# Residual rows seeded into PSUM for the down projections of an FFN

### What does this kernel compute?

```python
D_MODEL, D_FF, DEPTH = 1024, 2816, 2
for l in range(DEPTH):
    x = x + 0.5 * swiglu(rmsnorm(x, norm_ffn1[l]), w_ffn1_gate[l], w_ffn1_up[l], w_ffn1_down[l])
    x = x + mixer(rmsnorm(x, norm_mix[l]), ...)      # gated linear attention || band attention, then W_out
    x = x + 0.5 * swiglu(rmsnorm(x, norm_ffn2[l]), w_ffn2_gate[l], w_ffn2_up[l], w_ffn2_down[l])
y = rmsnorm(x, final_norm)

def swiglu(h, wg, wu, wd):
    return (jax.nn.silu(h @ wg) * (h @ wu)) @ wd
```

### What does the change do?

The products of the down units are accumulated onto x itself: ScalarE copies the tile of x into the unit's PSUM banks (`seed_unit`), the first matmul no longer clears the banks, and ScalarE copies the finished sum back to x (`take_unit`). The factors 0.5 and S go onto the up half of the hidden rows on VectorE: one more tensor_tensor of 128x1088 per pair of blocks, and the multiply of gate by up becomes a scalar_tensor_tensor with 0.5. VectorE's two operations per unit go away. The waits of TensorE for a free bank become waits for a seed, or for x's sum. The helper functions and the waits that only follow from this are cut here.

```diff
+def x_left(f, g, n):
+    layer, no = divmod(f, 2)
+    return layer * X_SUMS + no * (DOWN_UNITS + KT) + g * KT + n + 1
+
+def seed(f, g, n):
+    return (f * len(GROUPS) + g) * KT + n + 1
...
             def down(f, g):   # TensorE
...
                         if lo == 0:
                             pe.wait_ge(lo_ready, U + s + 3)
+                            pe.wait_ge(seeded, seed(f, g, s))
...
-                            mm = k_products(s, k, hh, hl, k == 0, k == tiles - 1, side[s])
+                            mm = k_products(s, k, hh, hl, k == 0, k == tiles - 1, side[s], onto=True)
...
                 for n in range(2, KT):
-                    products(U + n, n % 3, tiles, hh, hl, out=side[n % 2])
+                    products(U + n, n % 3, tiles, hh, hl, out=side[n % 2], ready=(seeded, seed(f, g, n)), onto=True)
...
             def block(b, begins, after):   # ScalarE
...
                 copy_out(b, "s2", part[:, 0, 1, :])
+                if after is None:
+                    f = b // BLOCKS
+                    g = [2 * i1 - 1 for _, i1 in GROUPS].index(b % BLOCKS)
+                    act.wait_ge(quad_made, 2 * (b - 1) + 2)
+                    for n in range(2):
+                        seed_unit(f, g, n)
...
+            def seed_unit(f, g, n):
+                m = down_order(f)[n]
+                if n > 1:
+                    act.wait_ge(x_summed, x_left(f, g, n - 2))
+                elif g:
+                    act.wait_ge(x_summed, x_left(f, g - 1, n))
+                elif f % 2 == 0 and f:
+                    act.wait_ge(x_summed, x_left(f, 0, 0) - 1)
+                act.activation(pair(n % 2, sides(f, g)[0]), two(x[:, m, :]), ACT.Copy).then_inc(seeded, 1)
+
+            def take_unit(f, g, n):
+                act.wait_ge(unit_done, down_unit(f, g, n) + 3)
+                act.activation(two(x[:, down_order(f)[n], :]), pair(n % 2, sides(f, g)[0]), ACT.Copy).then_inc(x_summed, 1)
...
             def down(f, g):   # ScalarE
...
                 for n in range(KT):
+                    take_unit(f, g, n)
                     if n < KT - 3:
                         split_hi(U + n + 3, n % 3, columns, U + n)
-                    elif last and no == 0 and n >= KT - 2:
+                    if n < KT - 2:
+                        seed_unit(f, g, n + 2)
+                    if last and no == 0 and n >= KT - 2:
                         split_hi(U + n + 2, n % 2, KT * P)
...
             def block_end(b):   # VectorE, b odd
                     dve.wait_ge(quad_made, 2 * b + 2)
+                    dve.tensor_tensor(ev[:, 1, :, :], ev[:, 1, :, :], S[:, :].unsqueeze(1).to_broadcast([P, 2, T]),
+                                      ALU.mult).then_inc(up_scaled, 1)
                     dve.wait_ge(silu_ready, pair + 1)
-                    dve.tensor_tensor(ev[:, 1, :, :], ev[:, 0, :, :], ev[:, 1, :, :], ALU.mult).then_inc(hid_made, 1)
+                    dve.wait_ge(up_scaled, pair + 1)
+                    dve.scalar_tensor_tensor(out=ev[:, 1, :, :], in0=ev[:, 0, :, :], scalar=0.5, in1=ev[:, 1, :, :],
+                                             op0=ALU.mult, op1=ALU.mult).then_inc(hid_made, 1)
...
             def down(f, g):   # VectorE
...
-                for n, m in enumerate(down_order(f)):
+                for n in range(KT):
...
-                    dve.wait_ge(unit_done, U + n + 3)
-                    dve.scalar_tensor_tensor(out=two(tmp[:, n % 2, :]), in0=pair(n % 2, side), scalar=0.5, in1=two(S[:, :]),
-                                             op0=ALU.mult, op1=ALU.mult).then_inc(evacuated, 1)
-                    dve.wait_ge(evacuated, U + n + 3)
-                    dve.tensor_tensor(x[:, m, :], x[:, m, :], tmp[:, n % 2, :], ALU.add).then_inc(x_summed, 1)
```

More of the change, by code:

```diff
@@ L349, in encoder_step @@
         evacuated = sem("evacuated")
+        seeded = sem("seeded")
         zh_ready = sem("zh_ready")
@@ L367, in encoder_step @@
         quad_made = sem("quad_made")
-        scaled = sem("scaled")
+        scaled, up_scaled = sem("scaled"), sem("up_scaled")
         hid_made = sem("hid_made")
@@ L682, in _, with k_products @@
             pe.sem_inc(prod_done, 2 * len(PRODUCTS))
-            def k_products(slot, k, hi, lo, first, last, out=None):
+            def k_products(slot, k, hi, lo, first, last, out=None, onto=False):
                 if out is None:
@@ L691, in k_products, with products @@
                                        z[:, k, a * HALF:(a + 1) * HALF],
-                                       start=(first and n == 0), stop=(last and n == 2))
+                                       start=(first and n == 0 and not onto), stop=(last and n == 2),
+                                       skip_group_check=onto)
                 return mm
-            def products(U, slot, k_tiles, hi, lo, before_k=None, order=None, freed=None, out=None):
+            def products(U, slot, k_tiles, hi, lo, before_k=None, order=None, freed=None, out=None, ready=None, onto=False):
                 pe.wait_ge(lo_ready, U + 3)
-                pe.wait_ge(evacuated, U + 1)
+                pe.wait_ge(*(ready or (evacuated, U + 1)))
                 for n, k in enumerate(order or range(k_tiles)):
@@ L701, in products @@
                         before_k(n)
-                    mm = k_products(slot, k, hi, lo, n == 0, n == k_tiles - 1, out)
+                    mm = k_products(slot, k, hi, lo, n == 0, n == k_tiles - 1, out, onto)
                     if freed and n < k_tiles - 1:
@@ L727, in before_k @@
                     if k == KT - 2:
-                        pe.wait_ge(evacuated, U + 1)
                         stats(norm)
-                products(U, 0, KT, zh, zl, before_k)
+                products(U, 0, KT, zh, zl, before_k, ready=(x_summed, x_sum(norm, KT - 2)))
             weights = {"a11": (wh[0], wl[0], 0), "a12": (wh[0], wl[0], SUB), "s1": (yh, yl, SUB), "s2": (wh[1], wl[1], 0),
@@ L760, in first_pair, with units_left_before @@
                 stats(0)
+            def units_left_before(f, g):
+                if g == 0 and f % 2:
+                    return evacuated, down_unit(f, 0, 0) + 2
+                return x_summed, x_left(f, g, 0) - 1
             def block(f, i, mat):
@@ L770, in block @@
                     if mat == 1 and down_unit(f, g, 0):
-                        pe.wait_ge(evacuated, down_unit(f, g, 0) + 2)
+                        pe.wait_ge(*units_left_before(f, g))
                     elif mat == 0 and b:
@@ L803, in block @@
                         if first and p == "s3":
-                            pe.wait_ge(evacuated, down_unit(f, 0, 0) + 2)
+                            pe.wait_ge(*units_left_before(f, 0))
                             stats(f // 2 * 3 + f % 2 * 2)
@@ L859, in _ @@
                     for j in range(2):
-                        products(layer * UNITS + 2 * i + (MIX + 1 + j), (1 + j) % 2, KT, zh, zl)
+                        products(layer * UNITS + 2 * i + (MIX + 1 + j), (1 + j) % 2, KT, zh, zl,
+                                 ready=(x_summed, x_sum(norm, KT - 1)) if i + j == 0 else None)
                 pe.wait_ge(lo_ready, layer * UNITS + (ALPHA + 3))
@@ L1070, in _ @@
                 ffn(2 * layer + 1)
-            pe.wait_ge(evacuated, DEPTH * UNITS + 1)
+            pe.wait_ge(x_summed, x_sum(3 * DEPTH, KT - 2))
             stats(3 * DEPTH)
@@ L1664, in down @@
                 last = g == len(GROUPS) - 1
-                side = sides(f, g)[0]
                 layer, no = divmod(f, 2)
                 after = None if last and f != 1 else first_block(f, g) + columns // P
-                for n, m in enumerate(down_order(f)):
+                for n in range(KT):
                     if last and f != 1 and n > 1:
@@ L1789, in _ @@
                 token_factor(3 * layer + 1)
+                dve.wait_ge(x_summed, x_sum(3 * layer + 1, KT - 1))
+                dve.sem_inc(evacuated, DOWN_UNITS if layer == 0 else 2 * DOWN_UNITS)
                 dve.wait_ge(unit_done, U + (MIX + 3))
```

### What did one profiled run look like?

How to read it: one execution, slowest core, us unless ns; L and a number is a source line. 1 busy time by engine, 2 the same in 40 slices (tenths; PEclk the granted TensorE clock), 3 DMA queues, 4 the chain that set the end, 5 groups by cost and what they waited for, 6 DMA issues and landing times.

```text
span 2092.8 us, 38977 instructions
## 1 busy us (share of the span) xinstructions
PE 2058.7 (98%) x16360; PEld 2007.5 (96%) x16360; DVE 1394.1 (67%) x2017; ACT 984.1 (47%) x1536; POOL 140.2 (7%) x170
## 2 busy tenths in 40 slices
PE   8999999999999999999999999999999999999996
PEld 8999999999889999999999999999988899999996
DVE  7777577545547867668786766864545587685775
ACT  7445254332554635435563543532435565362551
POOL 1001000001110000000000000000020100000001
PEclk9999999999999999999999999999999999999998
DMA  6556463222214556646354653522231246464632
GB/s 200 142 143 169 134 162 99 91 72 95 85 63 122 149 160 169 169 124 159 110 149 125 174 158 112 151 81 85 80 128 63 86 119 160 131 165 118 166 99 72
DMA packets 98623, 263.54 MB, mean 126 GB/s; under 512 B 16273, under 2 KB 16321, under 8 KB 98449
## 3 DMA queue, kind: packets, MB, share of 16 engines
q1 hardware_dynamic: 74608, 200.13, 29.1%
q0 software_dynamic: 23840, 60.92, 14.8%
HBM read 253.71 MB, written 11.44 MB: 127 GB/s over the span
## 4 chain that ended last, share of the span: by engine, by line
PE 92%; DVE 4%; ACT 2%; issue 1%; DMA 0%; DVEq 0%; SPq 0%; ACTq 0%
PE pu L690 30%; PE pu L799 20%; PE px L799 20%; PE px L690 14%; PE px L976 2%; PE px L943 1%; PE px L954 1%; DVE S L1510 1%; PE px L719 1%; PE px L754 1%; PE px L914 0%; PE px L848 0%; DVE wl L1540 0%; DVE wl L1531 0%; PE px L885 0%
## 5 line engine op out<-in xcount | busy, mean ns | idle before, releaser
L1082 ACT ACTIVATE wh<-raw 128x1024 fp32r<-128x1024 f32 (+1 forms) x116 | 118.0, 1017 | 343.2 <-PE pu L690 227.8
L690 PE MATMUL pu<-zh,wh 128*128 128x272 f32 x1056 | 231.3, 300 | 2.5 <-DVE wl L1499 1.5
L690 PE MATMUL pu<-zh,wl 128*128 128x272 f32 x1056 | 218.0, 288 | 0.0
L690 PE MATMUL pu<-zl,wh 128*128 128x272 f32 x1056 | 218.0, 288 | 0.0
L1499 DVE TENSOR_TENSOR wl<-raw,wh 128x1024 fp32r<-128x1024 f32 (+2 forms) x140 | 163.1, 1165 | 48.2 <-ACT wh L1082 39.0
L690 PEld LDWEIGHTS pu<-zh,wh 128*128 128x128 f32 x1056 | 163.9, 188 | 23.3 <-issue 16.6
L690 PEld LDWEIGHTS pu<-zl,wh 128*128 128x128 f32 x1056 | 165.9, 188 | 0.0
L690 PEld LDWEIGHTS pu<-zh,wl 128*128 128x128 f32 x1056 | 165.3, 189 | 0.0
L588 POOL DMA_DIRECT2D raw_y<-in_gate_up x86 | 75.0, 872 | 1303.1 <-DMA raw_y<-in_gate_up 1303.1
L1531 DVE TENSOR_TENSOR wl<-raw,wh 128x1024 fp32r<-128x1024 f32 x86 | 105.2, 1224 | 59.8 <-ACT wh L1112 59.5
L1112 ACT ACTIVATE wh<-raw 128x1024 fp32r<-128x1024 f32 x86 | 91.1, 1060 | 109.8 <-PE px L799 37.6
(11 more groups left out here) (323 smaller groups left out, 6463.9 us busy)
## 6 DMA issues: line engine op xcount, KB each, us to landing
raw<-in_gate_up SPq DMA_DIRECT2D x88, 512.0 KB, 4.0
raw_y<-in_gate_up SPq DMA_DIRECT2D x88, 512.0 KB, 3.9
raw_y<-in_gate_up POOLq DMA_DIRECT2D x86, 512.0 KB, 5.5
raw<-in_down SPq DMA_DIRECT2D x64, 512.0 KB, 3.6
raw<-in_w_in SPq DMA_DIRECT2D x50, 512.0 KB, 3.4
raw_q<-in_gate_up SPq DMA_DIRECT2D x86, 256.0 KB, 4.1
raw<-in_down SPq DMA_DIRECT2D x32, 384.0 KB, 3.6
raw<-in_w_out SPq DMA_DIRECT2D x16, 512.0 KB, 3.5
```

Of the source, the lines that this page charges most:

```text
L690: mm = pe.matmul(out[:, a, 0:HALF], w[slot][:, k * P:(k + 1) * P], z[:, k, a * HALF:(a + 1) * HALF], start=(first and n == 0), stop=(last ...
L1082: act.activation(unit_hi[slot][0:rows, 0:columns], raw_of(("unit", U))[0:rows, 0:columns], ACT.Copy)\
```

### How fast was the old version?

| | |
|---|---|
| median of 3 runs | 2096.35 us |
| span of the profiled execution | 2092.8 us |
| TensorE matmul busy | 2058.7 us, 98% |
| VectorE busy | 1394.1 us, 67% |
| ScalarE busy | 984.1 us, 47% |
| granted clock of TensorE | 9 tenths or more in all slices but the last (8) |
| scale and evacuate (L1674), VectorE | 96 times, 0.72 us each (median 725 ns) |
| idle of VectorE before L1674 for TensorE | 90.3 + 90.1 us |
| TensorE's wait for `zxl` (L1582) at 1040 to 1065 us | 0.6 us, once |

### What happened to the run time?

The kernel now needs 0.73% more time.

The changed kernel takes 2111.34 us (median of 4 runs, 2110.5 to 2112.27) against 2096.34 us for the kernel before on the same chip: ratio 1.0073, 95% interval 1.0061 to 1.0085. It is 15.0 us slower, and the predicted range of 2095 to 2103 us did not hold it. The profiled span grew from 2092.8 to 2108.8 us.

The account below looks back on a forecast made before the run. TensorE was taken to bound the kernel where the change acts. Terms of +1.3, +1.6 and -0.8 us were summed to about +2 us, giving 2098.2 us, with 2095 to 2103 holding it 8 times in 10.

Parts of the forecast that it names:

- The step that failed: Down units: take, split and seed, some 2.5 us, fit within a unit of 4.5 or 6.0 us, so off the path.
- The alternative told for a slower kernel: Seeds wait in ScalarE's in-order queue, 0.15 us in each of 72 later units: 2109 us; slower by over 0.2%: chance 0.12.
- The hidden chain: Before the first group's down stage: new 1.29 us multiply delays the last hidden rows; 0.3 us stall, four times, +1.3 us.
- Between the two layers: ScalarE takes the last unit before scaling, squaring and weight split, so the last tile is scaled later: +1.6 us.
- At the end: Two steps of 0.72 us become one copy of 0.7 ahead of the last square: -0.8 us.
- The three terms as written: Hidden rows before the down stage +1.3 us, between the layers +1.6, at the end -0.8; stated sum about +2 us.
- That nothing else is hidden: Nothing is taken from or added to TensorE; time moves only where a changed hand-over opens or closes its wait.

### Why was the prediction wrong?

The prediction was 2098.2 us, no real change, with a range of 2095 to 2103; the time was 2111.34 us against 2096.34. The kernel has 12 down stages: eight long ones of 8 hidden tiles (384 matmuls) and four short ones of 6 (288 matmuls). The take is ScalarE's copy of a unit's finished sum back to x, the seed its copy of x into the banks of a unit to come, and the weight split its copy of the high part of a later unit's weights.

**The main cause is the late seed of unit 2 in each of the 12 down stages.** TensorE ends units 0 and 1 together: it does both without the last two hidden tiles, then the last two of unit 0, and then the last two of unit 1, which are 12 matmuls or 1.5 us. Unit 2 uses unit 0's banks. In the time from unit 0's end to the end of unit 1 (1.29 us in the trace, from the start of the take), ScalarE has to copy unit 0 out (0.62 us), split the next weights (1.05 us) and copy x in (0.62 us). TensorE restarted 0.94 us late and the long stages grew by 1.01 us each, from 48.10 to 49.11. With only the order on ScalarE turned, seed ahead of the weight split, the long stages took 48.30 us and the kernel was 5.1 us instead of 15.0 us slower than before. With ScalarE left as it was and TensorE given four tiles instead of two between the ends of units 0 and 1 in the eight long stages, those stages took 48.10 us again and the kernel was 7.2 us slower. Two independent ways of closing the same gap remove it, the first all but 0.2 us a stage.

**The step that failed** is "A unit lasts 4.5 or 6.0 us (36 or 48 matmuls), and take, split and seed are some 2.5 us: off the path." Both figures were about right (2.23 us were measured from the start of the take to TensorE's restart), but the distance between the ends of units 0 and 1 is not a unit's length. The prediction knew the two-pass order, since it used it to find when the last hidden tiles are needed, and did not ask the same order when banks come free. By an estimate from its own numbers, 2.5 us against 1.5 us would have given 1 us a stage, 12 us in all and about 2110 us. By the trace the seeds cost 8.1 us in the eight long stages and 3.1 us in the four short ones (147.5 against 144.4 us in the changed kernel without its new multiply by the token factor): 11.2 of some 16 us. The alternative told for a slower kernel named the right queue, but put 0.15 us on 72 units; it was 0.8 to 1.0 us on 12 units and nothing at most others. That its 2109 us lies near the measured time is luck.

**The hidden chain** (one more multiply of 1.29 us before the last hidden tiles) was seen, in the right four stages, and sized at 0.3 us each, 1.3 us. With the token factor alone on the kernel before it cost 0.68 us each, 2.7 us: a recorded wait of 0.4 us and a restart on top of it. The mechanism was right, the term too small by half. The prediction had TensorE need the last hidden tiles at 96.2 us, 6.0 us after the 90.13 us at which the chain of waits begins the stage. The timeline of the kernel before has the stage's first matmul earlier, at 89.97 us, so that they are needed at 95.97 us. And the multiply moved the chain by 1.40 us (the next operation starts that much after it), not by 1.29 us. With these two TensorE comes out 0.5 us late instead of 0.3. In the run it was 0.60 us late, and the pair of matmuls behind the wait took 0.1 us longer to follow.

**The short stages cost more than seed and chain added up**: 3.1 + 2.7 = 5.8 us of the 7.8. The fourth FFN's stage, where no weight load was late, grew by 1.49 us, about what the two make together (0.78 + 0.68). The other three grew by 2.0 to 2.3 us. In those ScalarE stood at a weight split for a load: in the second FFN until 754.31 us and in the third until 1128.57 us, with the copy of the last hidden tiles behind it, and in the first until 103.82 us, with the seed of unit 3 behind it. ScalarE's queue passes a late load on to whatever stands behind it. Why these loads landed late in that execution was not tried; it stays open, and is worth about 2 us. Late loads are not new: in the kernel before, ScalarE stood 3.26 us for one at the start of a long stage, until 1896.77 us, and the stage still took its 48.10 us. With the longer second pass in the long stages alone, the four short stages, unchanged, grew by 1.5 to 1.9 us, 6.6 us in all instead of 7.8.

**Between the two layers**, where ScalarE does the take of the last tile and other work before it scales that tile, +1.6 us were forecast. The scaled copy started 2.66 us after the take instead of the 3.2 us of the sum, and TensorE's wait for what follows went from 0.6 to 1.7 us, +1.1 us. **At the end**, one copy instead of two operations, -0.8 us forecast; the wait for the last square went from 1.8 to 0.9 us. Both were right in kind; the first was half a microsecond too large, the second nearly right. The three terms as written (+1.3, +1.6, -0.8) add up to +2.1 us, or 2098.4 us; the 0.2 us to the stated 2098.2 change nothing.

**That nothing else is hidden** was right. Accumulating onto filled banks costs TensorE nothing that shows: with the pass lengthened and the seed first, seven of the eight long stages take 48.10 to 48.12 us as before, with all 96 accumulations onto x in place, and the eighth (48.78 us) has a wait of 0.4 us for late hidden tiles. The Trainium skill, in "PSUM — Partial Sum Buffer" (section "The four PSUM rules"), says that writes of ScalarE neither set nor clear the status bits by which a matmul adds or overwrites, and that a matmul which does not clear the bits first adds to what they wrote only where the bit is set, as it is after a matmul wrote there. No run here measures it.

### What carries over to other kernels?

When a buffer's hand-over gets a new owner or a longer chain, compare that chain with the shortest distance between two releases, not with the usual one: a pipeline that starts its first two items in a shared pass frees its first buffers almost together. On an engine that works in order, put what another engine waits for (the seed) ahead of what it does not wait for yet (a split needed a unit later). An engine's freed time (75 us of VectorE here) is worth nothing where that engine was waiting anyway and TensorE has as much to do as before: even with the seed first and the factor left out, the kernel took 2097.84 us against 2095.7 us. And a queue that gains work has to be checked at its tightest moment.

### What did the runs show of the hardware?

A wait of TensorE costs more than its record. Where the wait for the seed reads 0.78 us the stage grew by 1.01 us, where the wait for the hidden tiles reads 0.4 us the stage grew by 0.68 us, and a hand-over missed by 0.14 us cost 0.2 us with no wait recorded at all. The weight loads of TensorE show a part of it. The timeline of weight loads, kernel after:

```profile
224.47 0.19 PEld L702 LDWEIGHTS pu<-hh,wl 128*128 128x128 f32 x1
225.62 0.30 PEld L702 LDWEIGHTS pu<-hh,yh 128*128 128x128 f32 x2 [0.97 <-issue]
225.85 0.31 PEld L702 LDWEIGHTS pu<-hl,yh 128*128 128x128 f32 x2
```

The first weight load of unit 2 starts at 225.62, after the seed's end at 225.51, although its weights had been ready (their split on VectorE began at 219.16 us and took 1.22): it waited with its matmul, and from this matmul pair to the next it took 0.32 us instead of 0.25. The Trainium skill, in "TensorE: Matmul & The Clock Gate" (section "Step-by-step: what each phase is for"), says that weight loads are pulled ahead of matmuls that are still running, where the row groups do not conflict or the load goes to the background weight buffer. At this wait the trace shows no such overlap. In the kernel's program the wait stands ahead of the weight load too, and no run has them the other way round. For a sum, the cost is what the gaps between the matmuls' starts, at the wait and just behind it, exceed their usual distance by, not the wait's record.
